# Head 0's values for three token blocks made between its queries and keys, in a buffer of their own, with four x buffers; all folds of the Fourier input on VectorE

**Profile.** How to read it: one execution, slowest core, us unless ns; L and a number is a source line. 1 busy time by engine, 2 the same in 40 slices (tenths; PEclk the granted TensorE clock), 3 DMA queues, 4 the chain that set the end, 5 groups by cost and what they waited for, 6 DMA issues and landing times.

```text
span 4446.9 us, 65135 instructions; the slowest of 8 cores (4428.6 to 4446.9 us)
## 1 busy us (share of the span) xinstructions
PE 4251.1 (96%) x24067; PEld 2158.9 (49%) x24067; DVE 2161.6 (49%) x4343; ACT 1253.3 (28%) x2117; POOL 562.3 (13%) x532
## 2 busy tenths in 40 slices
PE   2599999999999899999999999999999999999999
PEld 1365575575565554444444444444444444444444
DVE  3633324234234556688755555555555552212444
ACT  2534224234234221177632222322222220000000
POOL 3200000000001236565200000000000000000000
PEclk9999999999999999999999999999999999999999
DMA  9725635535535158777343242342333427337553
GB/s 199 183 52 107 120 70 114 110 75 120 95 74 106 41 183 246 209 209 207 92 81 75 53 82 56 66 81 51 70 59 63 107 57 266 135 130 259 200 188 115
DMA packets 265097, 534.45 MB, mean 120 GB/s; under 512 B 61648, under 2 KB 187120, under 8 KB 241616
## 3 DMA queue, kind: packets, MB, share of 16 engines
q0 software_dynamic: 50640, 233.39, 26.7%
q1 hardware_dynamic: 163600, 253.89, 18.0%
q10 hardware_dynamic: 50544, 43.00, 3.5%
HBM read 583.18 MB, written 162.58 MB: 168 GB/s over the span
## 4 chain that ended last, share of the span: by engine, by line
PE 90%; DMA 5%; DVE 2%; issue 1%; ACT 1%; POOL 0%; DVEq 0%; ACTq 0%; SPq 0%; POOLq 0%
PE ps L2386 34%; PE ps L2576 17%; PE ps L972 12%; PE ps L2137 6%; PE ps L1013 6%; PE ps L1041 3%; DMA wbuf<-w_ada 3%; PE ps L951 3%; PE ps L1938 2%; PE ps L1115 2%; PE ps L1925 1%; DMA wad<-w_ada 1%; PE ps L1056 1%; PE ps L1078 1%; PE ps L1931 1%
## 5 line engine op out<-in xcount | busy, mean ns | idle before, releaser
L2386 PE MATMUL ps<-h2T_over,wu 128*128 128x512 bf16 x7040 | 1520.6, 379 | 0.0
L2386 PEld LDWEIGHTS ps<-h2T_over,wu 128*128 128x128 bf16 x7040 | 688.6, 98 | 829.2
L2576 PE MATMUL ps<-wd,zb 128*128 128x512 bf16 x3432 | 740.9, 379 | 0.0
L2407 ACT ACTIVATE cbuf<-ps,cvT 128x512 f32<-128x512 f32 x440 | 341.4, 777 | 972.5 <-PE ps L2386 972.5
L972 PE MATMUL ps<-hT,wbuf 128*128 128x512 bf16 x2560 | 586.0, 382 | 0.0
L2576 PEld LDWEIGHTS ps<-wd,zb 128*128 128x128 bf16 x3432 | 335.8, 98 | 404.9
L2444 DVE SCALAR_TENSOR_TENSOR cbuf<-ps,cvT,cbuf 128x511 f32<-128x511 f32 x352 | 263.5, 748 | 448.8 <-ACT cbuf L2407 448.5
L972 PEld LDWEIGHTS ps<-hT,wbuf 128*128 128x128 bf16 x2560 | 246.1, 98 | 272.9 <-issue 10.6
L2137 PE MATMUL ps<-wout,mxt_over 128*128 128x512 bf16 x1280 | 292.0, 388 | 4.2 <-DMA mxt_over<-mixT_d 4.2
L1013 PE MATMUL ps<-hT,wbuf 128*128 128x512 bf16 x1280 | 288.8, 383 | 3.4 <-DVE hT L408 3.4
L2447 DVE SCALAR_TENSOR_TENSOR cbuf<-ps,cvT,cbuf 128x511 f32<-128x511 f32 x352 | 263.9, 750 | 37.7 <-DVE cbuf L2444 1.4
(11 more groups left out here) (302 smaller groups left out, 4079.5 us busy)
## 6 DMA issues: line engine op xcount, KB each, us to landing
zb<-z_d SPq DMA_DIRECT2D x80, 704.0 KB, 6.8
wu<-w_up POOLq DMA_DIRECT2D x44, 1024.0 KB, 8.9
wad<-w_ada POOLq DMA_DIRECT2D x64, 512.0 KB, 6.4
wbuf<-w_in POOLq DMA_DIRECT2D x31, 1024.0 KB, 10.2
z_d<-zs SPq DMA_DIRECT2D x44, 640.0 KB, 3.7
wdb_d<-w_down POOLq DMA_DIRECT2D x44, 512.0 KB, 11.6
sg_d<-sgs SPq DMA_DIRECT2D x160, 128.0 KB, 2.1
x_d<-slot_over POOLq DMA_DIRECT2D x20, 1024.0 KB, 9.1
```

Source lines behind the costliest of these rows:

```text
L2386: mm = pe.matmul(PS[b][:, :], lhsT=wus[n % NWU][:, k, (j % 2) * 128:(j % 2 + 1) * 128], rhs=h2T[tb][:, k, :], start=(k == 0), stop=(k == K ...
L2407: act.activation(out=cb[:, part, tb * 512:(tb + 1) * 512], in_=PS[up_bank(s)][:, :], func=AF.Identity, bias=cvT[:, 3, blk:blk + 1], scale= ...
L2576: mm = pe.matmul(PS[bk][:, :], lhsT=zb[u % 2][jp][:, jl, ti * 128:(ti + 1) * 128], rhs=wd[jp][:, jl, qq * 512:(qq + 1) * 512], start=(jg = ...
```

**Starting point.**

| what | value |
|---|---|
| time, median of 3 runs | 4757.2 us (4466.29 to 4939.26) |
| profiled execution, its own time | 4448.47 us |
| its span, slowest core | 4446.9 us (cores 4428.6 to 4446.9) |
| TensorE busy | 4251.1 us, 96% of the span |
| VectorE busy | 2161.6 us, 49% |
| ScalarE busy | 1253.3 us, 28% |
| GpSimd busy | 562.3 us, 13% |
| chain that ended last, share of TensorE | 90% |
| mean granted TensorE clock, cores | 0.991 to 0.993 |

**Computes.**

```python
h = _layernorm(x) * (1.0 + sc1) + sh1
p = h @ w_in                                    # (B, T, 9232)
q, k, v, o, gates, fr, ga, gb = jnp.split(p, splits, axis=-1)
hm, C, n, m = _mlstm_bidir(heads(q) * HEAD_DIM ** -0.5, heads(k), heads(v), gates + b_gate, C0, n0, m0)   # 4 heads
hm = _layernorm(hm).transpose(0, 2, 1, 3) * w_hnorm.reshape(N_HEADS, HEAD_DIM)
hm = jax.nn.sigmoid(o) * hm.reshape(B, T, D_MLSTM)
fr = fr.reshape(B, T, 4, 256)                   # 4 channel groups
fr = jnp.fft.fft2(fr, axes=(1, 3), norm="ortho").real.reshape(B, T, D_FOURIER)
mixed = jax.nn.sigmoid(ga) * (hm @ w_br_m) + jax.nn.sigmoid(gb) * (fr @ w_br_f)
x = _layernorm(ALPHA * x + g1 * (mixed @ w_out), ln1_g, ln1_b)
# then a second modulated normalisation, SwiGLU with a width-3 convolution, and a last normalisation
```

**Patch.** Head 0's values of the first six pairs of token tiles (blocks 0 to 2) are produced after the second and the fourth product of each of these blocks, into a new buffer `v_first`; VectorE copies it into `vh` after the last score tile. `v_first` takes the place of the fifth x buffer, so the load of tile i waits for the scaling of tile i-4. The load of the values' weights is issued ahead of GpSimd's last eight additions of the position. In the Fourier branch VectorE makes all folded pieces and all folded weights. The cut lines are the same change from five to four x buffers.

```diff
@@ -248,7 +248,8 @@
     prowf = over("prowf", [96, 1024], F32, late_at)
     prow3 = over("prow3", [96, 1024], BF16, late_at + 4096)
-    xt = [over("xt%d" % b, [128, D], F32, (kh_at, kh_at + 8192, low_at, low_at + 8192, low_at + 16384)[b]) for b in range(5)]
+    xt = [over("xt%d" % b, [128, D], F32, (kh_at, kh_at + 8192, low_at, low_at + 8192)[b]) for b in range(4)]
+    v_first = over("v_first", [128, 12, 256], BF16, low_at + 16384)
     pcol = over("pcol", [128, 1024], F32, kh_at + 16384)
...
@@ -267,11 +268,11 @@
                          in_=posemb.rearrange("(r c) d -> r c d", c=64)[:, 0, 0:1024]).then_inc(*L_pr.up(part, 16))
         for i in range(NT):
-            b = i % 5
+            b = i % 4
             if 5 <= i < 9:
                 hold.wait_ge(*P.of(("ada", (4, 6, 8, 13)[i - 5])))
-            if i >= 5:
-                hold.wait_ge(*S.of(("xn", i - 5)))
+            if i >= 4:
+                hold.wait_ge(*S.of(("xn", i - 4)))
             sp.dma_start(out=xt[b][:], in_=x_rows(i)).then_inc(*X[b].up(i, 16))
...
@@ -318,11 +319,11 @@
         load_job(g, hold, 1)
         g.dma_start(out=wg[:], in_=w_gate).then_inc(*L_wg.up(0, 16))
+        load_job(g, hold, 2)
         g.memset(ones[:], 1.0).then_inc(*G.up("ones"))
         g.memset(MP[:], 0.0).then_inc(*G.up("mp0"))
         for i in range(8, 16):
             add_col(i)
-        load_job(g, hold, 2)
 
...
@@ -616,6 +617,9 @@
                             yield ("row", i + 2), None, None
                         yield ("t", i), None, None
+                    if x % 2 == 1 and tb < 3:
+                        yield ("v", tb * 2 + x // 2), n % 3, (V, S)[x // 2]
+                        n += 1
                 yield ("gates", tb), None, None
@@ -623,7 +627,7 @@
                 yield ("side", g + 2), None, None
                 n, ev = n + 2, ev + 1
-            for i2 in range(NT // 2):
+            for i2 in range(6, NT // 2):
                 yield ("v", i2), n % 4, (V, S)[ev % 2]
@@ -709,10 +713,10 @@
 
     def fp_line(p):
-        return G if XU[p // 4][0] == "O" and p % 2 == 0 else V
+        return V
 
     def wf_line(g):
-        return G if g < 2 else V
+        return V
 
@@ -785,6 +789,8 @@
             if h > 0:
                 hold.wait_ge(*V.of(("hg", h - 1, NT - 1)))
+            else:
+                hold.wait_ge(*V.of("vfirst"))
             sp.dma_start(out=whn[:], in_=w_hnorm[h * 256:(h + 1) * 256].partition_broadcast(128)).then_inc(
@@ -876,16 +882,10 @@
                 fill(FILL[h * 40 + 2 * n])
                 fill(FILL[h * 40 + 2 * n + 1])
-                if (h, n) == (NH - 1, 17):
-                    fold_weights(g, G, hold, 0)
         load_job(g, hold, 30)
         scan_over(hold)
         g.dma_start(out=wx4[:], in_=w_in[19]).then_inc(*L_wx4.up(0, 16))
         g.dma_start(out=wnq[:], in_=w_nyq).then_inc(*L_wnq.up(0, 16))
-        fold_weights(g, G, hold, 1)
-        for p in range(24):
-            if fp_line(p) is G:
-                fold_piece(g, G, hold, p)
 
@@ -1174,7 +1174,8 @@
         else:
             hold.wait_ge(*P.of(("v", h, s[1])))
-            copy(out=vh[:, s[1] * 2:s[1] * 2 + 2, 0:256], in_=PS[b][:, :].rearrange("p (a b) -> p a b", a=2)).then_inc(
+            vdst = v_first[:, s[1] * 2:s[1] * 2 + 2, :] if h == 0 and s[1] < 6 else vh[:, s[1] * 2:s[1] * 2 + 2, 0:256]
+            copy(out=vdst, in_=PS[b][:, :].rearrange("p (a b) -> p a b", a=2)).then_inc(
                 *ln.up(("v", h, s[1])))
@@ -1412,6 +1413,10 @@
                                           in1=mask2[:, d, :].unsqueeze(1).to_broadcast([128, 4, 128]),
                                           op=ALU.mult).then_inc(*V.up(("pt", h, s[1])))
+                    if (h, s[1]) == (0, 4):
+                        hold.wait_ge(*V.of(("v", 0, 4)))
+                        hold.wait_ge(*S.of(("v", 0, 5)))
+                        dve.tensor_copy(out=vh[:, 0:12, 0:256], in_=v_first[:]).then_inc(*V.up("vfirst"))
                 elif s[0] == "t":
@@ -1482,6 +1487,8 @@
             if i % 2 == 1:
                 fold_piece(dve, V, hold, i // 2)
+            if i in (4, 7):
+                fold_weights(dve, V, hold, i // 5)
         hold.wait_ge(*P.of("gmT"))
@@ -1490,8 +1497,8 @@
         fold_weights(dve, V, hold, 2)
         fold_weights(dve, V, hold, 3)
-        fold_piece(dve, V, hold, 5)
-        fold_piece(dve, V, hold, 7)
+        for p in (4, 5, 6, 7):
+            fold_piece(dve, V, hold, p)
         end_step(NH - 1, 8)
@@ -1500,8 +1507,8 @@
         for i in (11, 12, 13):
             end_step(NH - 1, i)
-        fold_piece(dve, V, hold, 13)
-        fold_piece(dve, V, hold, 15)
+        for p in (12, 13, 14, 15):
+            fold_piece(dve, V, hold, p)
         for gg in range(4):
@@ -1516,8 +1523,8 @@
         for i in (18, 19, 20):
             end_step(NH - 1, i)
-        fold_piece(dve, V, hold, 21)
-        fold_piece(dve, V, hold, 23)
+        for p in (20, 21, 22, 23):
+            fold_piece(dve, V, hold, p)
 
```

More of the change, by code:

```diff
@@ L258, in build_program @@
     L_cond, L_bada, L_cv, L_pc = line("cond_in"), line("bada_in"), line("conv_in"), line("poscol_in")
-    X = [line("x%d_in" % b) for b in range(5)]
+    X = [line("x%d_in" % b) for b in range(4)]
     L_pr = line("posrow_in")
@@ L337, in act_ln @@
             hold.wait_ge(*P.of(("tr1", i - 2, 1)))
-        act.activation(out=xn[i % 2][:], in_=xt[i % 5][:], func=AF.Identity, bias=mv[:, 4:5], scale=mv[:, 2:3]).then_inc(
+        act.activation(out=xn[i % 2][:], in_=xt[i % 4][:], func=AF.Identity, bias=mv[:, 4:5], scale=mv[:, 2:3]).then_inc(
             *S.up(("xn", i)))
@@ L381, in dve_stat1 @@
         b, mv = i % 2, mv1[i % 4]
-        hold.wait_ge(*X[i % 5].of(i))
+        hold.wait_ge(*X[i % 4].of(i))
         if i < 16:
@@ L385, in dve_stat1 @@
             for c2 in range(2):
-                xc = xt[i % 5][:, c2 * 512:(c2 + 1) * 512]
+                xc = xt[i % 4][:, c2 * 512:(c2 + 1) * 512]
                 dve.tensor_tensor(out=xc, in0=xc, in1=PS[row_bank(i) + c2][:, :], op=ALU.add).then_inc(*V.up(("xrow", i)))
@@ L391, in dve_stat1 @@
                 hold.wait_ge(*G.of(("xcol", i)))
-            dve.bn_stats(out=st1[b][:, c4, :], in_=xt[i % 5][:, c4 * 512:(c4 + 1) * 512]).then_inc(*V.up())
+            dve.bn_stats(out=st1[b][:, c4, :], in_=xt[i % 4][:, c4 * 512:(c4 + 1) * 512]).then_inc(*V.up())
         hold.wait_ge(*V.now())
```

**Predicted.** TensorE was taken to bound the kernel, at 96% of the span. Terms of 14 and 8 us gave 22 us off 4448 us, put near 4440 us by an unprofiled run of before at 4466 us; range 4410 to 4760 us.

**Effect.** Change in run time: -0.26%.

| what | before | after |
|---|---|---|
| time, median | 4464.07 us (9 runs) | 4453.45 us (9 runs) |
| lowest run | 4460.49 us | 4445.57 us |
| ratio, 95% interval | | 0.9974 (0.9963 to 0.9985) |
| span of the profiled execution | 4446.9 us | 4448.5 us |
| mean span of the 8 cores | 4439.1 us | 4432.5 us |

The account below looks back on a forecast made before the run.

Parts of the forecast that it names:

- About 15 of the 21 us can be taken by idle time.: Head 0's queries and keys: TensorE's idle time and a less paused clock take about 15 of six moved value products' 21 us.
- Four x buffers: First tiles: the fifth tile's load waits for the first tile, making GpSimd's modulation weights late, 15 us or more.
- the 14 us: Head 0: gain counted for moving six value products into TensorE's idle time among the queries and keys.
- The copy of the early values: Head 0: runs on VectorE under the last four value products and costs nothing if it ends before them.
- The fold collision, 8 us: Fourier start: folds on VectorE remove TensorE's 6.90 and 1.01 us waits and about 3 us of slow clock; 8 us net.
- Perhaps 3 us come back: Fourier start: four weight folds and more pieces on VectorE, with eight end steps leaving little slack, return perhaps 3 us.
- The strongest way to the other side: Four x buffers make modulation weights late, 15 us or more, and VectorE's folds hold Fourier products: about 4475 us.

**Why the prediction had the direction right and the size twice too large.**

The forecast was 22 us (14 from moving six of head 0's value products into TensorE's idle time, 8 from taking the folds off GpSimd); measured were 11.6 us, ratio 0.9974 (0.9963 to 0.9985). The sum taken off 4466 us gives 4444 us, which the forecast put at 4440. Both mechanisms were there, and both terms were mis-sized, the values' most of all.

- **The main cause of the gain** is that TensorE waits less in two places. In the whole change head 0's scan began 2.5 us earlier (4.8 us in a repetition), and the stretch from the scan's last sigmoid-gate product to the end of the Fourier input products was 5.5 us shorter. With the folds' half alone that stretch was 5.7 us shorter and the kernel took 0.9990 of the time; with the values' half alone the scan began 5.2 us earlier and the kernel took 0.9994 of the time. Neither of these two times is clear of noise by itself (intervals to 1.0003 and 1.0006), so which half is worth more in time stays open.
- **"About 15 of the 21 us can be taken by idle time."** This step failed: 7.6 us were. With the values' half alone, the products behind the three blocks of queries and keys shrank by 21.0 us and the blocks grew by 13.3 us. The 20.3 us of idle time were read from windows that began at 150 us. By TensorE's timeline, about 9 us of them lay ahead of the first moved product, not 5, in part ahead of the first query product at 154 us. Of the other 11.3 us, 6.5 us stayed: waits of 1.7 to 1.9 us while a tile still went through VectorE and ScalarE, and a row of 0.3 us hand-offs before the second half of a transposition. So 4.8 us of waits were filled, and the other 2.8 us of the 7.6 are TensorE's own work taking less time, which the higher granted clock explains (0.95 in both windows of the whole change, 0.88 and 0.90 before). Not all of the clock came back: on the slowest core two of the moved products came right after such waits and took 5.32 and 5.04 us instead of 3.66 (1.7 us too long in all, in the mean of the cores). That VectorE sets the longer waits is read from the traces: ahead of the 1.85 us wait it spent 5.26 us on a block's modulation before the tile's statistics, and ScalarE waited for these; no run took it away.
- **Four x buffers** had no term in the 14 us, only a place among the ways to a slower kernel, with 15 us. They cost 2 to 3 us: GpSimd waited 19.84 us instead of 14.42 for the fifth tile before it could issue further modulation weights, and the last product of these came at 146.3 us instead of 143.6; with five buffers, and the early values elsewhere, at 142.5 us. Part of it is taken up later, and the whole time with five buffers (ratio 0.9953) can't be told from that with four on the same chip (0.9960).
- **The copy of the early values** was forecast to cost nothing, and did: 0.95 us on VectorE, over 8 us before the last value product ended.
- **The fold collision, 8 us**, gave 5.5. What was to go went: TensorE's 6.90 us and 1.01 us waits, and VectorE's operation fell from 4.01 to 0.42 us. The Trainium skill, page "SBUF — State Buffer", section "SBUF: two separate sides", calls the port pair that the two engines share an exclusive lock, taken for a whole instruction also by VectorE operations with two SBUF inputs against a GpSimd operation that reads SBUF. The trace agrees: VectorE's took 3.96, 4.01 and 4.27 us beside GpSimd's of 4.07, 4.05 and 4.23 us, and each ended 0.3 us after GpSimd's.
- **"Perhaps 3 us come back" through VectorE's load.** This step named the wrong engine. VectorE cost 1.4 us. The rest came back through ScalarE: with the collision gone the end steps ran fast enough to reach their two `hmTh` buffers, whose stores had not landed, and TensorE waited 5.34 us on the slowest core (4.8 us in the mean of the longest wait), at the price of a slow clock behind it (the next 16 products took 5.71 us instead of 3.61). Sending these stores 7 us earlier changed little (from the scan's last sigmoid-gate product to the first Fourier product 22.3 us instead of 23.1), as the first then took 11.9 us to land instead of 5.7, beside three weight loads. With two of those loads held back that stretch took 18.0 us: the sigmoid gates' last store, which the queue waits for before it sends the head result's, landed after 7.6 us instead of 11.2, and the head result's first after 3.5 instead of 5.7. From 27.2 to 18.0 us are 9.2 us, of which the change by itself got 4.1.
- **The strongest way to the other side** was a real one in kind, late modulation weights, and five times too dear. That the time lay in the stated range says little for the forecast: the range was 350 us wide, for the spread of the runs and not for anything in the profile.

**What to carry to other kernels.**

A window's idle time is not room: list the waits in it one by one, drop those that stand ahead of the first moved instruction, and ask of each of the others whether its producer will be any earlier. When a stall is removed, look at the next resource of the faster stage, here a ring of two buffers emptied by small stores that shared the DMA engines with large weight loads. Look also at what stands ahead of such a store in its queue. A load that is not needed yet can wait until the store has landed: the two that were held back here were first used 29 and 38 us after their issue in the whole change.

**What the runs showed of the hardware that was not expected.**

A small store's time to land depended on the loads beside it. The same store of 128 KB, issued at the same point 2.1 us after the scan's last sigmoid-gate product, took 11.2 us to land (mean of eight cores) beside loads of 1024, 1024 and 512 KB, and 7.6 us (mean of four) when the last two of these were held back. Another store of 128 KB, sent 6.9 us after that product beside all three loads, took 11.9 us. The Trainium skill, page "DMA: Bandwidth & Descriptors", section "Queues, rings and completion order", says that each DMA engine takes turns between the queues that have work, a packet at a time. The 11.2 us fit a store that gets turns but not precedence; no run here separates that from a limit of the memory.
